# Half of an expert's down product in rounded passes, with GpSimd making the low weights

## The chip, the cores and the metric

The kernel runs on one core of a Trainium2 chip. The metric is the device time of one execution in microseconds. Five engines work side by side, each through its own instructions in order: TensorE (PE; its weight loads are shown as PEld), VectorE (DVE), ScalarE (ACT), GpSimd (POOL) and SyncE (SP), which issues transfers. They wait for each other by semaphores.

## The reference, cut to what matters

The whole is a decoder block over 2048 tokens and 16 meta tokens: projections, a convolution branch, attention, a merge, and then a mixture of 64 experts. Each token goes to the best of eight groups, and there to the best two of eight experts. The change touches only the experts' products:

```
def expert_block(args):
    xb, e = args
    hb = jax.nn.silu(xb @ w_gate[e]) * (xb @ w_up[e])   # 1024 -> 256, twice
    return hb @ w_down[e]                               # 256 -> 1024
```

All of it is float32. The sum over a token's two experts, weighted, is added to the token's row.

## The kernel before

The stages run one after the other: projection, attention, merge, route, experts. The last is the one at hand (`stage_experts`, from L2647). It treats one *job* per expert: up to 128 tokens that chose it, and a few further jobs at the end for experts with more (`over_further_jobs`). The order is written out by hand: each engine has a `step(n, ...)` that names its work in step n, and 63 steps follow each other (`over_first_jobs`).

Two ways of multiplying are in use. A plain float32 matmul (`down`, L2992) reads both operands as they are. A rounded product (`pair_matmuls`, L90) splits each operand into a high part, rounded to the type float32r, and a low part, the difference; three matmuls (high by high, high by low, low by high) go into the same sum. Gate and up are rounded products; the down product is plain, two halves of 512 columns with two blocks of 128 rows each.

Step n, engine by engine:

- SyncE: waits until the down product of job n-1 or so has left a room (`down_done`), loads down weights (L2637), then gate and up weights two megabytes at a time (L2633) once the low half that used their room is done (`gu_lo_ready`). There are three rooms for gate and up, and three for down.
- GpSimd: gathers the rows of a later job (L2863), gathers what was summed so far (L2875), waits until an earlier scatter has landed, and scatters the sum of job n-2 (L2889).
- TensorE: turns the scaled rows of job n+1 (L2951), gate and up of job n in two halves (L92 to L94) with the turning of the hidden rows of job n-1 between them (L2979), and last the down product of job n-1 (L2992).
- ScalarE: SiLU of job n-1 (L3047), the high part of the rows of job n+1 (L3041), the high weights of job n+1 in two halves (L2610), with the copy of the turned hidden rows of job n-1 between them (L3052).
- VectorE: hidden times up (L3123), the sum of job n-2 (L3138), the low part of the rows of job n+1 (L3111), the scaling of the rows of job n+2 (L3101), and the two low halves of gate and up of job n+1 (L2615).

Another place matters for the prediction: in the projection stage GpSimd splits weights (L407, L409) while VectorE runs a chain of 32 taps for each block of the convolution (L827).

Of the kernel before, what the change touches and what calls it, by code (L numbers as in the profile page):

```python
# [23 lines left out]
F32R = mybir.dt.float32r  # L24
# [1786 lines left out]
def stage_route(nc, x, norm2_g, w_group, b_group, w_router, b_router,  # L1811
# [9 lines left out]
    with ExitStack() as ctx:  # L1821
# [122 lines left out]
        def _(sp):  # L1944
# [33 lines left out]
            for e in range(2):  # L1978
                first_weights.load_gate_up(sp, e, expert_of(e))
                first_weights.load_down(sp, room_of(e), expert_of(e))  # L1980
            wait(sp, h_done, NT)
            first_weights.load_gate_up(sp, 2, expert_of(2))
# [172 lines left out]
        def _(act):  # L2155
# [47 lines left out]
            def split_first(n):  # L2203
                wait(act, first_weights.gate_up_loaded[n], 32)
                wait(act, h_done, NT)
                for half in range(2):
                    first_weights.split_high(nc, n, half)
# [316 lines left out]

class ExpertWeights:
# [7 lines left out]
    def __init__(self, ctx, nc, w_gate, w_up, w_down):  # L2533
# [9 lines left out]
                 for r, at in enumerate((self.DOWN0, self.DOWN1, self.DOWN2))]  # L2543
        self.high = [place(nc, at, f"weights_high{b}", [P, DC, 2, DE], F32R)
# [90 lines left out]

    def load_down(self, eng, b, e):
        eng.dma_start(self.down_rooms[b], self.sources[2][e].rearrange("(p c) n -> p c n", c=DE // P))\  # L2637
           .then_inc(self.down_loaded[b], 16)
# [8 lines left out]
def stage_experts(nc, weights, rows_d, table_d, jobs_d, out):  # L2647
# [11 lines left out]
    with ExitStack() as ctx:  # L2659
# [12 lines left out]
        scaled = sb(weights.OWN + 24576, "scaled", [P, 2, D])  # L2672
# [5 lines left out]
        hidden = sb(weights.FRONT + 1024, "hidden", [P, 2, DE])  # L2678
        hT = sb(weights.FRONT + 3072, "hT", [P, 2, HC, P])
# [39 lines left out]
        hT_ready = sem("hT_ready")  # L2719
        down_done = sem("down_done")  # L2720
# [9 lines left out]
        table_rows = table_d.rearrange("(r e) o -> r e o", e=EXPERTS)  # L2730

# [66 lines left out]
        def _(sp):  # L2798
            def load_gate_up(n):
                wait(sp, gu_lo_ready, (n - 3) * 2 + 6)  # L2800
                weights.load_gate_up(sp, n % 3, expert_of(n))
# [12 lines left out]
            load_gate_up(3)  # L2814
            wait(sp, weights.scattered, 32 * NT)
            sp.dma_start(whole[:, :, :], spread(table_rows[0:P, :, :])).then_inc(whole_loaded, 16)
            load_gate_up(4)
# [34 lines left out]
        def _(pool):  # L2852
# [67 lines left out]
            over_first_jobs(step, gather_further)  # L2920
            count = counts[0]
# [18 lines left out]
        def _(pe):  # L2940
# [5 lines left out]
            def turn_rows(n, b, q):  # L2946
                pe.wait_ge(rows_scaled, n + 1)
                pe.wait_ge(x_lo_ready, n + 1)
                by_chunk = scaled[:, b, :].rearrange("t (p c) -> t c p", c=DC)
# [24 lines left out]
            def turn_hidden(n, b):  # L2974

                pe.wait_ge(hidden_ready, n + 2)
                by_chunk = hidden[:, b, :].rearrange("t (p c) -> t c p", c=HC)
# [4 lines left out]
            def down(n, b, q):  # L2982
# [46 lines left out]
        def _(act):  # L3029
            act.sem_inc(hidden_ready, 1)  # L3030

            def high_gate_up(n, b, q, half):
                if half == 0:
                    wait(act, gu_loaded[raw_room(n, b)], times_raw_loaded(n, b, q) * 32)
                    wait(act, gu_done, n + 1)
                weights.split_high(nc, n, half)
# [24 lines left out]
            def step(n, b, q, before, after):  # L3061
# [15 lines left out]
            gate(EXPERTS - 2, 0)  # L3077
            take_hidden(EXPERTS - 2, 0)
# [9 lines left out]
        def _(dve):  # L3088
# [7 lines left out]
            def scale_rows(n, b, q):  # L3096
                r = room(n, b)
                wait(dve, rows_loaded[r], times_loaded(n, b, q) * 16)
                wait(dve, x_turned, n + 1)
                entry = table[:, n, :] if isinstance(n, int) and n < EXPERTS else from_row[:, b, :]  # L3100
                nc.vector.scalar_tensor_tensor(out=scaled[:, b, :], in0=rows[:, rows_room(n, b), :],  # L3101
# [18 lines left out]
            def times_up(n, b):  # L3120
                wait(dve, silu_ready, n + 1)
                wait(dve, hidden_turned, n + 1)
                nc.vector.tensor_tensor(hidden[:, b, :], silu[:, :], gu_bank[:, b, DE:2 * DE], ALU.mult)\  # L3123
                  .then_inc(hidden_ready, 1)

# [60 lines left out]
            def step(n, b, q, before, after):  # L3186
# [6 lines left out]
                if after >= 1:  # L3193
# [5 lines left out]
                    lower_gate_up(n + 1, 1 - b, 0)  # L3199
                    lower_gate_up(n + 1, 1 - b, 1)  # L3200
# [23 lines left out]
            times_up(EXPERTS - 2, 0)  # L3224
            with dve.If(count > 0):
# [86 lines left out]
```

## Time and profile before

| | us |
|---|---|
| median of three timed runs | 2536.58 (2535.61 to 2536.63) |
| profiled execution | 2528.12 |
| span of the profiled execution | 2526.4 |
| TensorE busy (share of the span) | 2427.0 (96%) |
| VectorE busy | 1869.4 (74%) |
| ScalarE busy | 1078.1 (43%) |
| GpSimd busy | 592.3 (23%) |

The page gives each engine's busy time; the shares are means over stages with different limits, so the stage is read from narrower windows. A timeline row gives start and duration in us, engine, line, operation, output and inputs, shape, and in brackets the idle time before it with what ended it. Several equal instructions in a row are merged into one (x2, x8).

### The profile page before, as it was taken

To read this page: it belongs to the slowest core of one execution; us is meant where nothing else is said; L and a number is where in the kernel's file an instruction comes from. 1 tells how busy PE (TensorE), PEld (TensorE's weight loads), DVE (VectorE), ACT (ScalarE), POOL (GpSimd) and SP (SyncE) were. 2 spreads that over 40 slices of the span, in tenths; PEclk is the share of its full clock that TensorE was granted. 3 is DMA by queue.
4 is the path that set the end of the run, shared out by engine and by line. 5 is a ranking of instruction groups with operands and counts; after the bars stand their busy time and mean duration, and the time that the engine had idled before them with its cause. 6 is when DMAs were issued, how large, how long until landed. Compare 5 with 4: busy or idle time off the path is not lost. (4 is left out here: it accounts for less than half of the span.)

```text
span 2526.4 us, 33363 instructions
## 1 busy us (share of the span) xinstructions
PE 2427.0 (96%) x12160; PEld 1997.2 (79%) x12160; DVE 1869.4 (74%) x2438; ACT 1078.1 (43%) x1583; POOL 592.3 (23%) x614
## 2 busy tenths in 40 slices
PE   6999999999999999999997999999699999999998
PEld 6898898999997878889896777777577777776664
DVE  7699999799512058889897875566688888887773
ACT  6101001455322158878885322232355555555440
POOL 1222122111111122223220001011543543223322
PEclk9999999999999999999999999999799999999999
DMA  5111112223235153344624787436499999999986
GB/s 178 42 59 50 59 59 75 84 85 126 85 131 162 50 153 102 102 118 117 170 87 127 209 245 250 167 138 247 163 347 343 377 376 368 371 373 370 353 319 206
DMA packets 180706, 470.02 MB, mean 186 GB/s; under 512 B 33877, under 2 KB 105011, under 8 KB 145980
## 3 DMA queue, kind: packets, MB, share of 16 engines
q1 hardware_dynamic: 133634, 371.81, 43.0%
q0 software_dynamic: 31120, 49.48, 5.8%
q10 hardware_dynamic: 15794, 46.67, 4.8%
q8 instruction: 95, 1.56, 0.3%
q14 instruction: 63, 0.52, 0.1%
HBM read 408.82 MB, written 118.29 MB: 209 GB/s over the span
## 5 line engine op out<-in xcount | busy, mean ns | idle before, releaser
L92 PE MATMUL project_bank<-project_xnT_hi,project_w_hi 128*128 128x412 f32 (+2 forms) x1312 | 485.2, 370 | 0.8 <-DVE project_work L814 0.7
L93 PE MATMUL project_bank<-project_xnT_lo,project_w_hi 128*128 128x412 f32 (+2 forms) x1312 | 484.3, 369 | 0.0
L94 PE MATMUL project_bank<-project_xnT_hi,project_w_lo 128*128 128x412 f32 (+2 forms) x1312 | 482.3, 368 | 0.0
L827 DVE SCALAR_TENSOR_TENSOR project_work<-project_work,project_taps 128x2048 f32<-128x2048 f32 x128 | 335.3, 2620 | 4.5
L92 PEld LDWEIGHTS project_bank<-project_xnT_hi,project_w_hi 128*128 128x128 f32 x1312 | 247.6, 189 | 26.4 <-issue 1.6
L94 PEld LDWEIGHTS project_bank<-project_xnT_hi,project_w_lo 128*128 128x128 f32 x1312 | 247.8, 189 | 22.8
L93 PEld LDWEIGHTS project_bank<-project_xnT_lo,project_w_hi 128*128 128x128 f32 x1312 | 247.5, 189 | 23.1
L2992 PE MATMUL experts_y_bank<-weights_down,experts_hT 128*128 128x512 f32 x544 | 245.7, 594 | 7.1 <-issue 6.3
L1384 DVE TENSOR_TENSOR attend_pT<-attend_t_bank,attend_pT 128x512 fp32r<-128x512 f32 (+3 forms) x352 | 213.8, 613 | 21.4 <-ACT attend_pT L1317 20.9
L1250 PE MATMUL attend_o_bank<-attend_pT,attend_values 128*128 128x256 f32 x1216 | 225.1, 304 | 4.6 <-DVE attend_pT L1384 4.6
L92 PE MATMUL experts_gu_bank<-weights_high,experts_xT_hi 128*128 128x512 f32 x512 | 214.3, 419 | 3.5 <-DVE experts_xT_lo L3111 2.5
L1317 ACT ACTIVATE attend_pT<-attend_t_bank 128x512 fp32r<-128x512 f32 (+3 forms) x352 | 184.5, 540 | 76.2 <-PE attend_t_bank L1236 74.1
L610 ACT ACTIVATE project_work<-project_bank,project_params 128x512 f32<-128x512 f32 x64 | 44.1, 690 | 392.3 <-PE project_bank L94 392.2
L407 POOL CAST project_w_hi<-project_w_raw 128x1024 fp32r<-128x1024 f32 x34 | 44.7, 1315 | 672.7 <-PE project_bank L94 658.5
L94 PE MATMUL experts_gu_bank<-weights_high,experts_xT_lo 128*128 128x512 f32 x512 | 202.2, 395 | 0.0
L93 PE MATMUL experts_gu_bank<-weights_low,experts_xT_hi 128*128 128x512 f32 x512 | 202.1, 395 | 0.0
L1236 PE MATMUL attend_t_bank<-first_ident,attend_probs 128*128 128x128 f32 x1216 | 190.8, 273 | 3.4 <-DVE attend_pT L1384 3.0
L2615 DVE TENSOR_TENSOR weights_low<-weights_room,weights_high 128x2048 fp32r<-128x2048 f32 x85 | 190.8, 2285 | 3.6 <-ACT weights_high L2610 3.6
L2992 PEld LDWEIGHTS experts_y_bank<-weights_down,experts_hT 128*128 128x128 f32 x544 | 101.7, 190 | 115.4 <-issue 110.1
L2610 ACT ACTIVATE weights_high<-weights_room 128x2048 fp32r<-128x2048 f32 x86 | 164.1, 1911 | 32.9 <-DMA weights_room<-in_w_up_dram 32.5
L1250 PEld LDWEIGHTS attend_o_bank<-attend_pT,attend_values 128*128 128x128 f32 x1216 | 167.7, 190 | 7.5 <-DVE attend_pT L1384 6.5
L1236 PEld LDWEIGHTS attend_t_bank<-first_ident,attend_probs 128*128 128x128 f32 x1216 | 148.4, 140 | 31.2 <-issue 8.5
(378 smaller groups left out, 4682.5 us busy)
## 6 DMA issues: line engine op xcount, KB each, us to landing
weights_down<-in_w_down_dram SPq DMA_DIRECT2D x68, 1024.0 KB, 14.9
weights_room<-in_w_gate_dram SPq DMA_DIRECT2D x45, 1024.0 KB, 10.0
weights_room<-in_w_up_dram SPq DMA_DIRECT2D x45, 1024.0 KB, 20.6
weights_third<-in_w_gate_dram SPq DMA_DIRECT2D x23, 1024.0 KB, 9.8
weights_third<-in_w_up_dram SPq DMA_DIRECT2D x23, 1024.0 KB, 19.8
project_w_raw<-in_w_in_dram SPq DMA_DIRECT2D x36, 512.0 KB, 4.4
qk_d<-project_work SPq DMA_DIRECT2D x16, 1032.0 KB, 5.4
gate_d<-project_work ACTq DMA_DIRECT2D x16, 1024.0 KB, 4.1
```

The lines of the kernel that those rows point to most:

```text
L92: pe.matmul(out, lhs[0], rhs[0], start=first, stop=False)
L93: pe.matmul(out, lhs[0], rhs[1], start=False, stop=False)
L94: return pe.matmul(out, lhs[1], rhs[0], start=False, stop=last)
L407: nc.gpsimd.tensor_copy(w_hi[:, b, :, 0:width], w_raw[:, b, :, 0:width]).then_inc(w_hi_ready, 1)
L827: nc.vector.scalar_tensor_tensor(out=work[:, 2, 0:SEQ], in0=work[:, 1, META - 1 + q:META - 1 + q + SEQ], scalar=taps[:, bass.ds(ct, 1), q] ...
L1236: m = nc.tensor.transpose(t_bank[:, j % 3, (t % 4) * P:(t % 4 + 1) * P], probs[:, u % BUF, t * P:(t + 1) * P], ident[:, :])
L1250: m = nc.tensor.matmul(out, values[:, h, t, :], pT[:, j % (LAG + 1), t % 4].rearrange("p k q -> p (k q)"), start=t == 0, stop=t == last)
L1317: nc.scalar.activation(pT[:, j % (LAG + 1), 0:n, 0, :], t_bank[:, j % 3, 0:n * P].rearrange("p (t q) -> p t q", q=P), ACT.Copy)\
L1384: nc.vector.tensor_tensor(pT[:, j % (LAG + 1), 0:n, 1, :], t_bank[:, j % 3, 0:n * P].rearrange("p (t q) -> p t q", q=P), raw(pT[:, j % (LA ...
L2610: nc.scalar.activation(self.high[n % 2][:, cut, :, :].rearrange("p c k n -> p k c n"), self.gate_up_rooms[n % 3][:, :, cut, :], ACT.Copy)\
L2615: eng.tensor_tensor(self.low[n % 2][:, cut, :, :].rearrange("p c k n -> p k c n"), self.gate_up_rooms[n % 3][:, :, cut, :], raw(self.high[ ...
L2992: m = nc.tensor.matmul(y_bank[:, b, half, :], hT[:, b, c, :], down_raw[r][:, c, cols], start=c == 0, stop=c == HC - 1)
```

## The change

- The down product of jobs 0 to 62 keeps its first 512 columns plain; the second 512 columns become a rounded product of three matmuls for each of the two blocks.
- For this ScalarE makes the high part of half the down weights (`high_down`) and of the turned hidden rows (in `take_hidden`, before the plain copy); VectorE makes the low part of the hidden rows (`lower_hidden`), between its two low halves of gate and up; GpSimd makes the low part of the down weights in their own room (`lower_down`), at the end of its step.
- TensorE waits for both low parts between the two halves of the down product.
- To make room, the scaled rows, the hidden rows and the turned hidden rows have one buffer each instead of two, with waits that are one job later.
- Gate and up are loaded in four transfers of half the size: the first halves before the down load, the second halves after it, each when its own low half is done; ScalarE waits for each half by itself, in the route stage too.

```diff
+    def load_gate_up_half(self, eng, n, e, half):
+        cut = slice(DC // 2 * half, DC // 2 * (half + 1))
+        loaded = (self.gate_up_loaded, self.out_loaded)[half][n % 3]
+        for k, w in enumerate(self.sources[0:2]):
+            eng.dma_start(self.gate_up_rooms[n % 3][:, k, cut, :], w[e].rearrange("(p c) n -> p c n", c=DC)[:, cut, :])\
+               .then_inc(loaded, 16)
...
         def _(sp):
-            def load_gate_up(n):
-                wait(sp, gu_lo_ready, (n - 3) * 2 + 6)
-                weights.load_gate_up(sp, n % 3, expert_of(n))
+            def load_gate_up_half(n, half):
+                wait(sp, gu_lo_ready, (n - 3) * 2 + (5 + half))
+                weights.load_gate_up_half(sp, n, expert_of(n), half)
...
             for n in range(5, EXPERTS):
+                load_gate_up_half(n, 0)
                 load_down(n - 2, n % 2, expert_of(n - 2))
-                load_gate_up(n)
+                load_gate_up_half(n, 1)
...
+            def lower_down(n):
+                wait(pool, down_hi_ready, SPLIT_BASE + n + 1)
+                nc.gpsimd.tensor_tensor(weights.down_low[room_of(n)], split_columns(n), raw(down_hi[:, :, :]),
+                                        ALU.subtract).then_inc(down_lo_ready, 1)
...
                 if before >= 2:
                     scatter(n - 2, b)
+                if before >= 1:
+                    lower_down(n - 1)
...
-                for half in range(2):
+                halved = isinstance(n, int) and n < EXPERTS - 1
+                for half in range(1 if halved else 2):
                     cols = slice(512 * half, 512 * (half + 1))
                     for c in range(HC):
-                        m = nc.tensor.matmul(y_bank[:, b, half, :], hT[:, b, c, :], down_raw[r][:, c, cols],
+                        m = nc.tensor.matmul(y_bank[:, b, half, :], hT[:, c, :], down_raw[r][:, c, cols],
                                              start=c == 0, stop=c == HC - 1)
+                if halved:
+                    pe.wait_ge(hT_lo_ready, HALVED_BASE + n + 1)
+                    pe.wait_ge(down_lo_ready, SPLIT_BASE + n + 1)
+                    for c in range(HC):
+                        m = pair_matmuls(nc.tensor, y_bank[:, b, 1, :], (hT_hi[:, c, :], hT_lo[:, c, :]),
+                                         (down_hi[:, c, :], weights.down_low[room_of(n)][:, c, :]),
+                                         c == 0, c == HC - 1)
...
             def take_hidden(n, b):
                 wait(act, hidden_turned, n + 3)
-                wait(act, down_done, n + 1)
-                nc.scalar.activation(hT[:, b, :, :], gu_bank[:, b, 0:DE].rearrange("p (c t) -> p c t", t=P),
+                wait(act, down_done, n + 2)
+                if isinstance(n, int) and n < EXPERTS - 1:
+                    nc.scalar.activation(hT_hi[:, :, :], gu_bank[:, b, 0:DE].rearrange("p (c t) -> p c t", t=P),
+                                         ACT.Copy)
+                nc.scalar.activation(hT[:, :, :], gu_bank[:, b, 0:DE].rearrange("p (c t) -> p c t", t=P),
                                      ACT.Copy).then_inc(hT_ready, 1)
+
+            def high_down(n):
+                wait(act, down_loaded[room_of(n)], uses_of_room(n) * 16)
+                wait(act, down_done, n + 2)
+                nc.scalar.activation(down_hi[:, :, :], split_columns(n), ACT.Copy).then_inc(down_hi_ready, 1)
...
                 if after >= 1:
                     high_x(n + 1, 1 - b)
+                if before >= 1:
+                    high_down(n - 1)
...
+            def lower_hidden(n):
+                wait(dve, hT_ready, n + 1)
+                nc.vector.tensor_tensor(hT_lo[:, :, :], hT[:, :, :], raw(hT_hi[:, :, :]), ALU.subtract)\
+                  .then_inc(hT_lo_ready, 1)
...
                     lower_gate_up(n + 1, 1 - b, 0)
+                    if before >= 1:
+                        lower_hidden(n - 1)
                     lower_gate_up(n + 1, 1 - b, 1)
```

## Rows read from the trace of the kernel before

**Rows 1.** Table by stage: us, busy us (instructions) of five engines, PEclk, DMA, GB/s.
```profile
2000.00:2100.00 100.00, 100.00 (x419) 70.86 (x418) 83.37 (x60) 53.81 (x49) 45.30 (x29) 1.00 0.96 372
...
2300.00:2400.00 100.00, 96.41 (x391) 65.91 (x390) 78.57 (x56) 50.69 (x48) 31.25 (x29) 1.00 0.93 360
```

**Rows 2.** Timeline of SyncE's issues of down weights: 61 such rows, three shown.
```profile
1830.88 0.33 SPq L2637 DMA_DIRECT2D weights_down<-in_w_down_dram  x1
...
2295.78 0.33 SPq L2637 DMA_DIRECT2D weights_down<-in_w_down_dram  x1
...
2446.39 0.34 SPq L2637 DMA_DIRECT2D weights_down<-in_w_down_dram  x1
```

**Rows 3.** Timeline of TensorE in one job.
```profile
2006.61 0.39 PE L93 MATMUL experts_gu_bank<-weights_low,experts_xT_hi 128*128 128x512 f32 x1
...
2009.17 3.60 PE L2992 MATMUL experts_y_bank<-weights_down,experts_hT 128*128 128x512 f32 x8
...
2012.60 1.04 PE L2951 MATMUL experts_x_bank<-route_ident,experts_scaled 128*128 128x128 f32 x8
```

**Rows 4.** Timeline of VectorE in the same job.
```profile
2002.70 1.28 DVE L3138 SCALAR_TENSOR_TENSOR experts_y_sb<-experts_y_bank,experts_whole,experts_rows 128x1024 f32<-128x1024 f32 x1 [1.02 <-PE experts_y_bank L2992]
2004.63 1.23 DVE L3111 TENSOR_TENSOR experts_xT_lo<-experts_x_bank,experts_xT_hi 128x1024 fp32r<-128x1024 f32 x1 [0.65 <-ACT experts_xT_hi L3041]
2005.77 1.33 DVE L3101 SCALAR_TENSOR_TENSOR experts_scaled<-experts_rows,experts_table,weights_gain 128x1024 f32<-128x1024 f32 x1
2007.03 4.48 DVE L2615 TENSOR_TENSOR weights_low<-weights_third,weights_high 128x2048 fp32r<-128x2048 f32 x2
2011.43 0.41 DVE L3123 TENSOR_TENSOR experts_hidden<-experts_silu,experts_gu_bank 128x256 f32<-128x256 f32 x1
2012.80 1.28 DVE L3138 SCALAR_TENSOR_TENSOR experts_y_sb<-experts_y_bank,experts_whole,experts_rows 128x1024 f32<-128x1024 f32 x1 [0.96 <-PE experts_y_bank L2992]
```

**Rows 5.** Timeline of ScalarE and GpSimd in that job and the next.
```profile
2003.57 1.03 ACT L3041 ACTIVATE experts_xT_hi<-experts_x_bank 128x1024 fp32r<-128x1024 f32 x1 [3.92 <-PE experts_x_bank L2951]
2004.49 1.91 ACT L2610 ACTIVATE weights_high<-weights_third 128x2048 fp32r<-128x2048 f32 x1
2005.85 1.01 POOL L2889 DMA_INDIRECT out_dram<-experts_y_sb,experts_table  x1 [3.64 <-DMA out_dram<-experts_y_sb,experts_table]
2006.57 0.39 ACT L3052 ACTIVATE experts_hT<-experts_gu_bank 128x256 f32<-128x256 f32 x1 [0.17 <-PE experts_gu_bank L2979]
2007.17 3.03 POOL L2863 DMA_INDIRECT experts_rows<-rows_d,experts_table  x1 [0.30 <-DVE experts_scaled L3101]
...
2010.50 1.87 POOL L2875 DMA_INDIRECT experts_rows<-out_dram,experts_whole  x1 [0.30 <-issue]
...
2016.83 1.20 POOL L2863 DMA_INDIRECT experts_rows<-rows_d,experts_table  x1 [0.31 <-issue]
```

**Rows 6.** Lines L827 and L409 (ns min/median/max), and timeline rows of VectorE and GpSimd.
```profile
L827 DVE SCALAR_TENSOR_TENSOR project_work<-project_work,project_taps x128: 2350/2352/4385, 93.6 to 448.2; 128x2048 f32<-128x2048 f32 x128
...
L409 POOL TENSOR_TENSOR project_w_lo<-project_w_raw,project_w_hi x34: 2387/2622/4336, 70.1 to 856.5; 128x1024 fp32r<-128x1024 f32 x34
...
115.71 4.33 POOL L409 TENSOR_TENSOR project_w_lo<-project_w_raw,project_w_hi 128x1024 fp32r<-128x1024 f32 x1
117.81 4.38 DVE L827 SCALAR_TENSOR_TENSOR project_work<-project_work,project_taps 128x2048 f32<-128x2048 f32 x1
...
1780.69 4.53 POOL L2615 TENSOR_TENSOR weights_low<-weights_room,weights_high 128x2048 fp32r<-128x2048 f32 x1
1783.27 0.31 DVE L2414 TENSOR_TENSOR route_logit<-route_r_bank,route_r_row 128x144 f32<-128x144 f32 x1 [3.84 <-PE route_r_bank L2090]
```

**Rows 7.** Waits of 2300 to 2400 us; queues at 2000 to 2100 us, then at 1600 to 1700.
```profile
ACT weights_high L2610 <- DMA weights_room<-in_w_up_dram: 19.6, 7, 4.2
...
q1 hardware_dynamic: 4299, 31.32, 78.7%
q0 software_dynamic: 4061, 5.79, 16.6%
...
q1 hardware_dynamic: 2016, 7.34, 21.4%
```

More of the change, by code:

```diff
@@ L1978, in _ @@
             for e in range(2):
-                first_weights.load_gate_up(sp, e, expert_of(e))
+                for half in range(2):
+                    first_weights.load_gate_up_half(sp, e, expert_of(e), half)
                 first_weights.load_down(sp, room_of(e), expert_of(e))
             wait(sp, h_done, NT)
-            first_weights.load_gate_up(sp, 2, expert_of(2))
+            for half in range(2):
+                first_weights.load_gate_up_half(sp, 2, expert_of(2), half)
             wait(sp, h_ready, NT + 2)
@@ L2203, in split_first @@
             def split_first(n):
-                wait(act, first_weights.gate_up_loaded[n], 32)
                 wait(act, h_done, NT)
                 for half in range(2):
+                    first_weights.wait_gate_up_half(wait, act, n, half)
                     first_weights.split_high(nc, n, half)
@@ L2543, in __init__ @@
                  for r, at in enumerate((self.DOWN0, self.DOWN1, self.DOWN2))]
+        self.down_low = [place(nc, at, f"weights_down_low{r}", [P, DE // P, D], F32R)[:, :, 512:D]
+                         for r, at in enumerate((self.DOWN0, self.DOWN1, self.DOWN2))]
         self.high = [place(nc, at, f"weights_high{b}", [P, DC, 2, DE], F32R)
@@ L2634, in load_gate_up, with wait_gate_up_half @@
                .then_inc(self.gate_up_loaded[r], 16)
+    def load_gate_up_half(self, eng, n, e, half):
[4 more added lines that the diff above has]
+               .then_inc(loaded, 16)
+    def wait_gate_up_half(self, wait, eng, n, half):
+        if half == 0:
+            wait(eng, self.gate_up_loaded[n % 3], (n // 3 + 1) * 32)
+        else:
+            wait(eng, self.out_loaded[n % 3], OUT_LOADS + (n // 3 + 1) * 32)
     def load_down(self, eng, b, e):
@@ L2671, in stage_experts @@
         rows, table, ident = weights.rows, weights.table, weights.ident
-        scaled = sb(weights.OWN + 24576, "scaled", [P, 2, D])
+        scaled = sb(weights.OWN + 24576, "scaled", [P, D])
+        down_hi = sb(weights.OWN + 28672, "down_hi", [P, HC, 512], F32R)
         xT_hi = sb(weights.OWN + 32768, "xT_hi", [P, 2, DC, P], F32R)
@@ L2677, in stage_experts @@
         silu = sb(weights.FRONT, "silu", [P, DE])
-        hidden = sb(weights.FRONT + 1024, "hidden", [P, 2, DE])
-        hT = sb(weights.FRONT + 3072, "hT", [P, 2, HC, P])
+        hidden = sb(weights.FRONT + 1024, "hidden", [P, DE])
+        hT = sb(weights.FRONT + 2048, "hT", [P, HC, P])
+        hT_hi = sb(weights.FRONT + 3072, "hT_hi", [P, HC, P], F32R)
+        hT_lo = sb(weights.FRONT + 4096, "hT_lo", [P, HC, P], F32R)
         whole = sb(weights.BEHIND_DOWN, "whole", [P, EXPERTS, ENTRY], I32)
@@ L2719, in stage_experts @@
         hT_ready = sem("hT_ready")
+        hT_lo_ready, down_hi_ready, down_lo_ready = (weights.merged_hi_ready, weights.out_hi_ready,
+                                                     weights.out_lo_ready)
+        HALVED_BASE, SPLIT_BASE = NT, DC + 1
         down_done = sem("down_done")
@@ L2813, in _ @@
             wait(sp, rows_loaded[room_of(0)], 16)
-            load_gate_up(3)
+            for half in range(2):
+                load_gate_up_half(3, half)
             wait(sp, weights.scattered, 32 * NT)
             sp.dma_start(whole[:, :, :], spread(table_rows[0:P, :, :])).then_inc(whole_loaded, 16)
-            load_gate_up(4)
+            for half in range(2):
+                load_gate_up_half(4, half)
             for n in range(5, EXPERTS):
+                load_gate_up_half(n, 0)
                 load_down(n - 2, n % 2, expert_of(n - 2))
-                load_gate_up(n)
+                load_gate_up_half(n, 1)
                 if n == FIRST_LIST:
@@ L2948, in turn_rows @@
                 pe.wait_ge(x_lo_ready, n + 1)
-                by_chunk = scaled[:, b, :].rearrange("t (p c) -> t c p", c=DC)
+                by_chunk = scaled[:, :].rearrange("t (p c) -> t c p", c=DC)
                 for c in range(DC):
@@ L2976, in turn_hidden @@
                 pe.wait_ge(hidden_ready, n + 2)
-                by_chunk = hidden[:, b, :].rearrange("t (p c) -> t c p", c=HC)
+                by_chunk = hidden[:, :].rearrange("t (p c) -> t c p", c=HC)
                 for c in range(HC):
@@ L3032, in high_gate_up @@
             def high_gate_up(n, b, q, half):
+                weights.wait_gate_up_half(wait, act, n, half)
                 if half == 0:
-                    wait(act, gu_loaded[raw_room(n, b)], times_raw_loaded(n, b, q) * 32)
                     wait(act, gu_done, n + 1)
@@ L3077, in _ @@
             gate(EXPERTS - 2, 0)
+            high_down(EXPERTS - 2)
             take_hidden(EXPERTS - 2, 0)
@@ L3098, in scale_rows @@
                 wait(dve, rows_loaded[r], times_loaded(n, b, q) * 16)
-                wait(dve, x_turned, n + 1)
+                wait(dve, x_turned, n + 2)
                 entry = table[:, n, :] if isinstance(n, int) and n < EXPERTS else from_row[:, b, :]
-                nc.vector.scalar_tensor_tensor(out=scaled[:, b, :], in0=rows[:, rows_room(n, b), :],
+                nc.vector.scalar_tensor_tensor(out=scaled[:, :], in0=rows[:, rows_room(n, b), :],
                                                scalar=entry[:, 2:3].bitcast(F32), in1=weights.gain[:, :],
```

9 lines of the change are left out of this document (7 added, 2 removed).

## The prediction

> **What bounds the kernel now.** I read the page first for the engines' shares over time, then a table by stage, then one steady job of the experts' stage engine by engine, then the loads, and last every place where GpSimd and VectorE compute at once. The change touches only the experts' stage, from about 1805 us on, so the stage's table comes before the averages.
>
> In the steady part TensorE is busy all the time (100.00 of 100 us) at a granted clock of 1.00, and VectorE 83.37; the 16 DMA engines are busy 0.96 of the time. Between 2300 and 2400 us TensorE falls to 96.41 [rows 1]. The reader is to see two limits close together: TensorE sets the pace, and the loads are almost as slow.
>
> The pace itself is read from the load of the down weights, which SyncE issues the moment a down product has finished: 1830.88 us to 2295.78 us holds 46 jobs of 10.106 us, and from there to 2446.39 us there are 14 jobs of 10.758 us [rows 2]. In that second part ScalarE waits for weights (19.6 us in 100 for two of the three rooms) [rows 7]: there the loads set the pace.
>
> Inside one job, TensorE's down product is 8 passes (its four fp32 matmuls show as two passes each) from 2009.17 to 2012.60 us, 3.43 us or 0.429 us a pass. A rounded matmul of the same 128x512 shape takes 0.233 us (11 of them from 2006.61 to 2009.17) [rows 3]. VectorE's job runs from 2002.70 to 2012.80 us, 10.10 us, with idle time of 0.65 and 0.96 us in it: 8.49 us of work, 1.61 us of slack [rows 4].
>
> **The change part by part.** All times are of the profiled execution, 2528.12 us (span 2526.4). The three timed runs have a median of 2536.58 us, 8.5 us more; I add the difference that I work out to that median.
>
> *TensorE, the halved down product.* Half 0 keeps 4 of the 8 passes, 1.715 us. Half 1 becomes 2 x 3 rounded matmuls at 0.233 us, 1.40 us instead of 1.715. Gain 0.32 us a job; TensorE's own job would be 9.79 us. Over the 60 jobs counted above that is 19 us, if TensorE stayed the limit.
>
> *ScalarE.* New are the rounding of half the down weights (128x1024; the nearest row is the same size from PSUM, 1.03 us) and a second copy of the turned hidden rows (128x256, 0.39 us) [rows 5]. ScalarE is busy some 54 us in 100, so 5.4 us a job become 6.8: hidden by its wait for the next turned rows, 3.92 us in each job [rows 5]. The rounding stands in front of the first half of the next job's high weights, which move from about 1.9 to 3.0 us after the down product's end; VectorE starts on that half only at 4.4 us (2007.03 against 2002.5, one job before 2012.60), so nothing is late by it. If VectorE came earlier, it would cost at most that 1.0 us.
>
> *VectorE, the low part of the hidden rows.* One 128x256 subtraction. The row of that size takes 0.41 us [rows 4]; back to back, instructions overlap by 0.08 us, so 0.33 us. Both inputs lie in SBUF.
>
> *GpSimd, the low part of the down weights.* One 128x1024 subtraction, both inputs in SBUF; the same form took 2.387 us at the shortest [rows 6]. GpSimd has the time: it is busy under half. What matters is what this does to VectorE. In the first stage, GpSimd's subtraction of this very size ran beside VectorE's chain of 128x2048 operations, which also read two SBUF operands. The GpSimd instruction that started at 115.71 us lasted 4.33 us instead of 2.39: it stood until VectorE's instruction ended at 117.78. Then VectorE's next, started at 117.81, lasted 4.38 us instead of 2.352, until GpSimd had finished and 2.35 us more. The two took turns; VectorE lost 2.03 us. An operation with one operand in PSUM is not held up: at 1783.27 us, inside GpSimd's 4.53 us, such a one took 0.31 us [rows 6].
>
> Would the two meet in the new kernel? Count from the end of a down product (0). ScalarE has the turned rows rounded at 2.0 us, then the down weights at 3.0, and only then may GpSimd begin. In its order it also stands behind the scatter of the sum, which waits for VectorE's sum (over at 1.4 us at the earliest; 3.3 us in the job shown, 2005.85 against 2002.5, since the scatter before must have landed) and issues for 1.0 us [rows 5]. So GpSimd asks at about 3.1 to 4.6 us. VectorE meanwhile does the sum and the low part of the rows, both with one operand in PSUM, until 3.2 us, and then until 8.8 us only operations with two SBUF operands: scaling 1.26 us and the two low halves of gate and up, 4.48 us [rows 4]. TensorE needs the result by about 8.3 us (2009.17 plus half 0's 1.715). So they meet in every job, and since VectorE's sequence is without gaps there, it loses about 2.03 us each time.
>
> VectorE's job is then 8.49 + 0.33 + 2.03 = 10.85 us. That is more than TensorE's 9.79 and uses up all 1.61 us of slack: VectorE becomes the limit. The waits that TensorE gains (for the low hidden rows, which VectorE makes after the first low half) are part of this: TensorE stands in the middle of the down product until about 9.0 us (3.2 + 1.2 + 2.03 + 2.24 + 0.33), with the next turn of rows queued behind it. Bounds for the loss: nothing, if the two never met, and 2.39 us, if no part of GpSimd's instruction overlapped. I take 2.03, from the row that shows the same pair; the whole 2.39 is rival 3.
>
> *Loads by halves.* A half of gate or up has rows of 4 KB instead of 8 KB, and each half is asked for as soon as its own low half is done; the first now goes ahead of the down load, some 4 us earlier than today. SyncE issues five loads a job instead of three; its queue idles between jobs. DMA work today: 78.7% + 16.6% of 10.11 us is 9.63 us a job. The queue moved 31.32 MB in 78.7 us there, 398 GB/s while busy; with 4 KB rows in the stage before it moved 7.34 MB in 21.4 us, 343 GB/s [rows 7]. If that held for the 2 MB of gate and up in each job (5.3 us), they would take 0.85 us more: 10.5 us a job at the worst, nothing at the best. Under 10.85 both are hidden; with a faster job they would not be. The larger lead can give at most the wait for weights at the end, 0.65 us in each of 14 jobs, 9 us, and that only where the job itself falls under 10.76.
>
> *At nothing:* the single buffers for scaled rows, hidden rows and turned hidden rows wait for the transposition or the down product just before, which the same engines have already waited for at that point; ScalarE's wait for the down weights comes some 3.7 us earlier than TensorE's did, and they are issued more than two jobs ahead. If one of these were late, the job would grow by that time.
>
> **Sum.** 60 jobs x 10.85 us = 651 us instead of 464.9 + 150.6 = 615.5 us: +35.5 us. I leave the first two jobs, and the five further lists after 2446 us, as they are. 2536.6 + 35 = 2572 us. Its own range: VectorE's job between 10.5 us (a loss of 1.7 us, partly beside PSUM operations) and 11.05 us (a loss of 2.23, halfway to the whole instruction): +14 to +48 us, 2551 to 2584 us.
>
> **Rivals.**
> 1. *No meeting, TensorE stays the limit.* If GpSimd falls beside VectorE's PSUM operations and idle time, or delays only itself, VectorE has 8.82 us and the job is TensorE's 9.79 us, provided that the loads keep up: 60 x 9.79 = 587 us, -28 us, 2508 us; at a load pace of 10.0 us, -15 us, 2521 us. It decides from the point at which GpSimd asks: before 3.2 us with a short operation, or after VectorE's last low half began (about 6.6 us). For it speaks that some of the first stage's 34 subtractions ran undisturbed (2.387 us at the shortest, median 2.622) [rows 6]; against it, that both of its gates here (rounding, scatter) open at 3 to 4.6 us. 0.19.
> 2. *Loads take the gain.* VectorE is not held, but the loads, already at 0.96, need about 10.2 us a job: 612 us, -3 us, no change. 0.08.
> 3. *The whole instruction is lost.* VectorE waits from the start of GpSimd's subtraction to its end: 8.49 + 0.33 + 2.39 = 11.21 us a job, 60 x 11.21 = 673 us, +57 us, 2594 us. For it: nothing in the rows says that the next pair would overlap by as much. Against it: 2.03 us in the row [rows 6]. 0.11. The Trainium skill (SBUF — State Buffer, "Who interferes with whom") says it in this form: a VectorE instruction with two SBUF inputs and a GpSimd instruction that reads SBUF exclude each other, and the second stands until the first has finished. The trace agrees that they exclude each other, and shows 0.36 us less.
> 4. *GpSimd is the limit too.* Its own DMA instructions last 3.03 and 1.87 us instead of 1.20 when they start beside VectorE's low halves [rows 5]. Scatter 1.0, subtraction 4.3, gathers 3.0 and 1.9, four gaps of 0.3: 11.4 us a job, +68 us, 2605 us. Against it: with short gathers (1.2 us each) it has 8.9 us. 0.11.
>
> **How the numbers follow.** The forecast has 0.51, rival 1 0.19, rival 2 0.08, rivals 3 and 4 0.11 each. A measurement of this kernel can tell about 0.2% (5 us) from no change. Slower: 0.73 (the forecast, rivals 3 and 4); same: 0.08; faster: 0.19. The range runs from 2521 us, which takes in the weaker end of rival 1, to 2604 us.
>
> **What would show it.** Right: VectorE's first low half after the scaling (or the scaling itself) lasts about 4.3 instead of 2.28 us in each job; VectorE is busy without gaps; TensorE waits in the middle of the down product for VectorE; down loads are issued 10.85 us apart throughout, with no late slowing. Wrong: VectorE's instructions keep their lengths while GpSimd subtracts, or TensorE stays at 100% with 9.8 us between the down loads. The rounded half itself is confirmed by six passes at 0.23 us.

## The result and the profile after

The changed kernel takes 2618.53 us (median of 4 runs, 2615.96 to 2619.62); the kernel before, on the same chip, 2536.1 us (4 runs, 2528.7 to 2536.63). The ratio on record is 1.0338 (95% interval 1.032 to 1.0356, which holds the 1.0325 of the two medians): slower by 82 us, where 35.5 were forecast, and above the stated range (2604).

First the table by stage of the changed kernel (columns as in [rows 1]: us; busy us and instructions of PE, PEld, DVE, ACT, POOL; PEclk; DMA share; GB/s).

```profile
2000.00:2100.00 100.00, 87.18 (x385) 65.13 (x386) 99.67 (x63) 55.04 (x60) 62.13 (x35) 1.00 0.92 327
...
2300.00:2400.00 100.00, 85.92 (x376) 63.15 (x375) 100.00 (x63) 52.70 (x60) 60.39 (x34) 1.00 0.91 325
```

VectorE has gone from 83.37 to 99.67 and 100.00 of 100 us, TensorE from 100.00 to 87.18, at the same granted clock of 1.00. The transfers carry less than before (327 GB/s, not 372), and the late stretch looks like the early one. Only one engine has no idle time left, and it is VectorE.

Next the pace, read as in [rows 2] from SyncE's loads of the down weights; 61 rows from the first to the last shown.

```profile
1834.92 0.33 SPq L2657 DMA_DIRECT2D weights_down<-in_w_down_dram  x1
...
2106.82 0.33 SPq L2657 DMA_DIRECT2D weights_down<-in_w_down_dram  x1
2118.46 0.33 SPq L2657 DMA_DIRECT2D weights_down<-in_w_down_dram  x1
...
2537.82 0.34 SPq L2657 DMA_DIRECT2D weights_down<-in_w_down_dram  x1
```

A steady job is 11.65 us (2106.82 to 2118.46 is one), not 10.106 and then 10.758. The 60 jobs take 702.9 us instead of 615.5, 87.4 us more; the first of these loads is issued 4.0 us later; what follows the last is as long as before (2617.9 - 2537.8 = 80.1 us, before 2526.4 - 2446.4 = 80.0). The span's 91.5 us are accounted for; they are more than the 82 us between the medians because the profiled execution of before (2528.12 us) lies 8 us under its median.

Now VectorE and GpSimd between two down loads (timeline of the changed kernel: start, us, engine, line, output<-inputs; rows of other engines in between are left out, but for ScalarE's rounding).

```profile
2107.20 0.41 DVE L3183 TENSOR_TENSOR experts_hidden<-experts_silu,experts_gu_bank 128x256 f32<-128x256 f32 x1
2107.53 1.27 DVE L3203 SCALAR_TENSOR_TENSOR experts_y_sb<-experts_y_bank,experts_whole,experts_rows 128x1024 f32<-128x1024 f32 x1
...
2108.64 1.05 ACT L3110 ACTIVATE experts_down_hi<-weights_down 128x1024 fp32r<-128x1024 f32 x1
2108.78 1.22 DVE L3171 TENSOR_TENSOR experts_xT_lo<-experts_x_bank,experts_xT_hi 128x1024 fp32r<-128x1024 f32 x1
...
2109.63 1.01 POOL L2922 DMA_INDIRECT out_dram<-experts_y_sb,experts_table  x1 [4.03 <-DVE experts_y_sb L3203]
2109.92 4.26 DVE L3161 SCALAR_TENSOR_TENSOR experts_scaled<-experts_rows,experts_table,weights_gain 128x1024 f32<-128x1024 f32 x1
2110.67 2.42 POOL L2934 TENSOR_TENSOR weights_down_low<-weights_down,experts_down_hi 128x1024 fp32r<-128x1024 f32 x1
...
2113.24 1.84 POOL L2896 DMA_INDIRECT experts_rows<-rows_d,experts_table  x1 [0.16 <-issue]
...
2114.10 2.28 DVE L2622 TENSOR_TENSOR weights_low<-weights_third,weights_high 128x2048 fp32r<-128x2048 f32 x1
2115.39 1.86 POOL L2908 DMA_INDIRECT experts_rows<-out_dram,experts_whole  x1 [0.31 <-issue]
2116.30 0.41 DVE L3188 TENSOR_TENSOR experts_hT_lo<-experts_hT,experts_hT_hi 128x256 fp32r<-128x256 f32 x1
2116.64 2.28 DVE L2622 TENSOR_TENSOR weights_low<-weights_third,weights_high 128x2048 fp32r<-128x2048 f32 x1
...
2116.77 0.50 PE L92 MATMUL experts_y_bank<-experts_down_hi,experts_hT_hi 128*128 128x512 f32 x1 [1.56 <-DVE experts_hT_lo L3188]
```

Against [rows 4], one old instruction is longer and one is new. The scaling takes 4.26 us instead of 1.33 (1.28 is its median before), and the low part of the hidden rows (L3188) is added; everything else kept its length. The scaling starts at 2109.92 and ends 1.09 us after GpSimd's subtraction (2113.09), so it stood for 3.17 us: 0.75 us before the subtraction began, while GpSimd was still issuing the scatter, and all of its 2.42 us. TensorE waits 1.56 us for the low hidden rows in the middle of the down product. The first row of the next fence shows that 4.26 us is the median of all 64 scalings (ns, min/median/max).

```profile
L3161 DVE SCALAR_TENSOR_TENSOR experts_scaled<-experts_rows,experts_table,weights_gain x64: 1262/4260/4281, 1807.0 to 2529.3; 128x1024 f32<-128x1024 f32 x64
...
L2934 POOL TENSOR_TENSOR weights_down_low<-weights_down,experts_down_hi x63: 2402/2422/7392, 1826.2 to 2551.8; 128x1024 fp32r<-128x1024 f32 x63
```

The scatter alone does not hold the scaling: in the kernel before, a scatter (L2889) from 2015.51 to 2016.52 us lay over a scaling from 2015.88, which took 1.27 us.

```profile
2015.51 1.01 POOL L2889 DMA_INDIRECT out_dram<-experts_y_sb,experts_table  x1 [3.14 <-DMA out_dram<-experts_y_sb,experts_table]
2015.88 1.27 DVE L3101 SCALAR_TENSOR_TENSOR experts_scaled<-experts_rows,experts_table,weights_gain 128x1024 f32<-128x1024 f32 x1
```

### The profile page after: what moved, and what is told of

The parts are those of the page before. It is cut to its first block and busy times, and to the rows that moved or that the text cites. A ratio compares the mean times of both kernels' runs of the same rounds, so it can differ in the third digit from the quotient of the medians.

```text
span 2617.9 us, 34129 instructions
## 1 busy us (share of the span) xinstructions
PE 2427.1 (93%) x12286; PEld 2021.7 (77%) x12286; DVE 2063.2 (79%) x2501; ACT 1141.6 (44%) x1709; POOL 791.5 (30%) x677
## 5 line engine op out<-in xcount | busy, mean ns | idle before, releaser
L827 DVE SCALAR_TENSOR_TENSOR project_work<-project_work,project_taps 128x2048 f32<-128x2048 f32 x128 | 335.3, 2620 | 4.5
L3161 DVE SCALAR_TENSOR_TENSOR experts_scaled<-experts_rows,experts_table,weights_gain 128x1024 f32<-128x1024 f32 x64 | 254.5, 3976 | 1.7 <-DMA experts_rows<-rows_d,experts_table 1.7
L3090 ACT ACTIVATE experts_xT_hi<-experts_x_bank 128x1024 fp32r<-128x1024 f32 x64 | 65.7, 1026 | 342.7 <-PE experts_x_bank L2992 342.7
L2622 DVE TENSOR_TENSOR weights_low<-weights_room,weights_high 128x2048 fp32r<-128x2048 f32 x85 | 198.0, 2331 | 1.9 <-ACT weights_high L2617 1.9
```

The lines of the kernel that those rows point to most:

```text
L827: nc.vector.scalar_tensor_tensor(out=work[:, 2, 0:SEQ], in0=work[:, 1, META - 1 + q:META - 1 + q + SEQ], scalar=taps[:, bass.ds(ct, 1), q] ...
L2622: eng.tensor_tensor(self.low[n % 2][:, cut, :, :].rearrange("p c k n -> p k c n"), self.gate_up_rooms[n % 3][:, :, cut, :], raw(self.high[ ...
L3161: nc.vector.scalar_tensor_tensor(out=scaled[:, :], in0=rows[:, rows_room(n, b), :], scalar=entry[:, 2:3].bitcast(F32), in1=weights.gain[:, :],
```

## The experiments

The disputed point was why the scaling stands for longer than the subtraction lasts. Two theories: the subtraction, its inputs ready (the rounding ended at 2109.69), holds VectorE off already while it queues behind the scatter; or the running subtraction costs VectorE that much wherever it lies. Beside it stood the question what the halved down product would be worth without GpSimd.

**GpSimd writes and doesn't read.** The subtraction becomes a fill with zeros, so the low part of half of the down weights is left out of the result. Waits and order stay.

```
-                nc.gpsimd.tensor_tensor(weights.down_low[room_of(n)], split_columns(n), raw(down_hi[:, :, :]),
-                                        ALU.subtract).then_inc(down_lo_ready, 1)
+                nc.gpsimd.memset(raw(weights.down_low[room_of(n)]), 0.0).then_inc(down_lo_ready, 1)
```

> GpSimd fills the low half of the down weights with zeros (a write, nothing read) instead of subtracting; the low part of these weights is left out of the product. Theory A (VectorE stands for the read access that GpSimd's subtraction has claimed): the scaling falls from 4.26 to 1.28 us, VectorE has 8.8 us a job, and the job is TensorE's 9.8 us or what the loads allow, up to 10.3: 2505 to 2545 us. Theory B (the loads in 4 KB rows are what holds the job): stays near 11.6 us a job, 2615 us.

Measured: 2529.76 us (10 runs), ratio to before 0.9989 (0.9978 to 1.0). Its scaling (ns, min/median/max) and two timeline rows of one job, then its table by stage, and last a wait at 2040 to 2450 us (us in total, times, longest):

```profile
L3160 DVE SCALAR_TENSOR_TENSOR experts_scaled<-experts_rows,experts_table,weights_gain x64: 1266/1275/1305, 1802.1 to 2440.6; 128x1024 f32<-128x1024 f32 x64
...
2012.39 1.27 DVE L3160 SCALAR_TENSOR_TENSOR experts_scaled<-experts_rows,experts_table,weights_gain 128x1024 f32<-128x1024 f32 x1
2012.43 0.97 POOL L2934 MEMSET weights_down_low<- 128x1024 f32 x1
```

```profile
1900.00:2000.00 100.00, 100.00 (x452) 76.88 (x451) 90.02 (x73) 63.90 (x70) 52.68 (x40) 1.00 0.94 356
2000.00:2100.00 100.00, 98.37 (x434) 74.01 (x434) 86.17 (x69) 64.79 (x70) 55.47 (x40) 1.00 0.99 374
```

```profile
ACT experts_down_hi L3109 <- DMA weights_down<-in_w_down_dram: 47.7, 37, 2.6
```

The whole loss goes with GpSimd's reading. TensorE is the limit again at first, with 9.83 us between the down loads (forecast for that case: 9.79); from about 2040 us on, with the DMA engines at 0.97 to 0.99, the jobs take 9.3 to 12.3 us, 10.49 on average, and ScalarE's rounding waits for the down weights in nearly all of them. So even where GpSimd costs VectorE nothing, TensorE's gain is lost again, and the waits seen point to the transfers. The Trainium skill (SBUF — State Buffer, "Who interferes with whom") says that a VectorE instruction with two SBUF inputs contends with GpSimd instructions that read SBUF, not with those that only write it. The trace agrees: the fill lies inside the scaling (the two rows above), takes 0.97 us there (median 0.96), and leaves the scaling at 1.275.

**The subtraction ahead of the scatter.**

```
+                if before >= 1:
+                    lower_down(n - 1)
                 if before >= 2:
                     scatter(n - 2, b)
-                if before >= 1:
-                    lower_down(n - 1)
```

> GpSimd subtracts before the scatter of the sum instead of behind it. Theory A with the claim made while the scatter before it still runs: the subtraction starts 0.9 us earlier, the scaling lasts 3.3 to 3.4 us instead of 4.26, the job 10.75 us, 2560 to 2570 us. Theory C (4.26 us is the subtraction's own cost to VectorE wherever it stands): 4.26 us, 11.65 us a job, 2618 us.

Measured: 2579.99 us (2578.61 to 2582.19), ratio 1.0188 (1.0173 to 1.0204). Timeline of one job, then the waits (us in total, times, longest) of 1900 to 2500 us:

```profile
2107.26 2.42 POOL L2934 TENSOR_TENSOR weights_down_low<-weights_down,experts_down_hi 128x1024 fp32r<-128x1024 f32 x1 [1.64 <-ACT experts_down_hi L3110]
2107.40 3.37 DVE L3161 SCALAR_TENSOR_TENSOR experts_scaled<-experts_rows,experts_table,weights_gain 128x1024 f32<-128x1024 f32 x1
```

```profile
POOL weights_down_low L2934 <- DMA out_dram<-experts_y_sb,experts_table: 68.0, 24, 5.5
```

With nothing ahead of it, the subtraction costs the scaling 2.09 us (3.37 - 1.28), the forecast's 2.03 nearly. In undisturbed stretches the job is 10.73 to 10.76 us; in others the subtraction comes late behind the wait for an earlier scatter's landing (the row of waits), which is why the total is still above the forecast. This run doesn't part the theories alone, since the scatter has moved too.

**A gate between scatter and subtraction.** The order is that of the changed kernel. One word per partition of a new buffer (`gate_word`, whose line is left out here) is filled in between, and the subtraction waits for that; so it can't be ready before the scatter is through.

```
             def lower_down(n):
+                nc.gpsimd.memset(gate_word[:, :], 0.0).then_inc(rows_zeroed, 1)
+                wait(pool, rows_zeroed, n + 2)
                 wait(pool, down_hi_ready, SPLIT_BASE + n + 1)
```

> The changed kernel, but between the scatter and the subtraction GpSimd writes one word per partition and waits for it, so that the subtraction cannot be handed out before the scatter has been issued. Theory A1 (the subtraction claims the read access already while it stands behind the scatter): the scaling runs its 1.28 us, the subtraction stands until it ends, the low half after it lasts about 4.3 us, VectorE loses 2.0 to 2.1 us instead of 3.0, the job is 10.75 us, 2560 to 2580 us. Theory A2 (no claim in the queue: 3 us is what the pair costs at this place): the scaling stays at 4.2 us or the low half takes 5.2, and the time at 2618 us.

Measured: 2573.73 us (2572.85 to 2576.76), ratio 1.0174 (1.0158 to 1.019). Timeline of VectorE and GpSimd in one job, then two of SyncE's down loads:

```profile
2102.11 1.01 POOL L2923 DMA_INDIRECT out_dram<-experts_y_sb,experts_table  x1 [1.48 <-DVE experts_y_sb L3206]
2102.41 1.27 DVE L3164 SCALAR_TENSOR_TENSOR experts_scaled<-experts_rows,experts_table,weights_gain 128x1024 f32<-128x1024 f32 x1
...
2103.12 0.12 POOL L2934 MEMSET experts_gate_word<- 128x1 f32 x1
...
2103.32 2.64 POOL L2937 TENSOR_TENSOR weights_down_low<-weights_down,experts_down_hi 128x1024 fp32r<-128x1024 f32 x1
...
2104.01 4.10 DVE L2622 TENSOR_TENSOR weights_low<-weights_room,weights_high 128x2048 fp32r<-128x2048 f32 x1 [0.34 <-ACT weights_high L2617]
```

```profile
2099.31 0.33 SPq L2657 DMA_DIRECT2D weights_down<-in_w_down_dram  x1
2110.20 0.33 SPq L2657 DMA_DIRECT2D weights_down<-in_w_down_dram  x1
```

An added instruction and an added wait make the kernel some 42 us faster (the version of the next experiment, as slow as the changed kernel, took 2615.7 us beside it). The scaling starts beside the scatter as before the change and takes 1.27 us. Now it is GpSimd that stands (2.64 us), until the scaling ends at 2103.68; then the first low half stands until 2105.96 and lasts 4.10 us instead of 2.28. That is the alternation of [rows 6], and the job is 10.88 us (2099.31 to 2110.20 is one), where the forecast had 10.85. The theory of the queue holds, and the other falls: the same subtraction at the same place costs 2.16 us (1.82 and a wait of 0.34 for ScalarE), not 2.98.

The changed kernel shows both outcomes itself, and where the hold begins. Four rows of one of its jobs, in which the rounding is over at 2087.16:

```profile
2087.38 1.01 POOL L2922 DMA_INDIRECT out_dram<-experts_y_sb,experts_table  x1 [4.33 <-issue]
2087.39 1.27 DVE L3161 SCALAR_TENSOR_TENSOR experts_scaled<-experts_rows,experts_table,weights_gain 128x1024 f32<-128x1024 f32 x1
2088.42 2.52 POOL L2934 TENSOR_TENSOR weights_down_low<-weights_down,experts_down_hi 128x1024 fp32r<-128x1024 f32 x1
2088.99 4.10 DVE L2622 TENSOR_TENSOR weights_low<-weights_room,weights_high 128x2048 fp32r<-128x2048 f32 x1 [0.33 <-ACT weights_high L2617]
```

Here the scaling started 0.01 us after the scatter and wasn't held, though the subtraction's inputs had been ready for 0.23 us, as in the other jobs; the loss of 1.82 us fell on the low half, as with the gate, and the job took 10.89 us. In the changed kernel and in the version of the next experiment together, 113 scalings that start 0.28 to 0.31 us after the scatter take 4.24 to 4.28 us; five that start 0.00 to 0.22 us after it take 1.26 or 1.27, two of them with inputs ready for 1.0 and 2.4 us. With the gate, 57 that start at 0.28 to 0.31 us take 1.27 or 1.28. So ready inputs are not enough: in these rows the queued subtraction holds VectorE off only when the scatter ahead of it has run for a while, somewhere between 0.22 and 0.28 us, and a few hundredths of a microsecond decide which engine stands.

**Whole loads, with GpSimd's subtraction.** The changed kernel with gate and up loaded whole, as before the change.

```
-                load_gate_up_half(n, 0)
                 load_down(n - 2, n % 2, expert_of(n - 2))
-                load_gate_up_half(n, 1)
+                load_gate_up(n)
```

> The changed kernel with gate and up loaded whole again, as before the change. Theory A (VectorE's work and its stand for GpSimd's subtraction set the job): still 11.65 us a job, 2610 to 2622 us. Theory B (part of the loss comes from the loads in 4 KB rows): lower by more than 10 us.

Measured: 2615.7 us, ratio 1.0337 (1.0321 to 1.0353), with 11.65 us a job. The halves have no part in the loss.

**Halved loads alone,** the other way round: the kernel before, with these lines of the change and none of the rest.

> The kernel before with the loads by halves alone. Theory A: the early jobs stay at 10.11 us (TensorE), the late ones keep or lose part of their 0.65 us: 2525 to 2540 us. If 4 KB rows cost what 343 instead of 398 GB/s say, the loads need 10.5 us a job: 2545 to 2560 us. Theory B: 11.6 us a job, 2610 us.

Measured: 2530.51 us, ratio 0.9992 (0.9983 to 1.0001): no change. The queue of the loads at 2100 to 2200 us (packets, MB, share of 16 engines' time), first here and then in the kernel before:

```profile
q1 hardware_dynamic: 7093, 31.04, 82.7%
```

```profile
q1 hardware_dynamic: 4287, 31.20, 79.1%
```

Loaded by halves, nearly the same megabytes cost 82.7 us of the engines' time instead of 79.1: 375 GB/s while busy against 394, or about 0.4 us a job. The earlier start of the first half gains nothing visible against that.

**VectorE makes the low down weights,** after the low hidden rows; GpSimd has nothing new to do.

```
-            def lower_down(n):
-                wait(pool, down_hi_ready, SPLIT_BASE + n + 1)
-                nc.gpsimd.tensor_tensor(...
+            def lower_down(n):
+                wait(dve, down_hi_ready, SPLIT_BASE + n + 1)
+                nc.vector.tensor_tensor(...
...
                         lower_hidden(n - 1)
+                        lower_down(n - 1)
```

> VectorE itself makes the low part of the down weights, after the low hidden rows; GpSimd computes nothing. Theory A: the scaling is 1.28 us, the new subtraction 1.2 us, VectorE 8.49 + 0.33 + 1.15 = 9.97 us a job, so 10.0 to 10.3 us: 2525 to 2550 us, 75 us below the changed kernel although VectorE computes more. Theory B: no gain, 2615 us.

Measured: 2542.14 us (2540.64 to 2544.09), ratio 1.0041 (1.0028 to 1.0054), with 10.28 us a job up to 2204 us and 10.70 on average behind that. VectorE's own subtraction takes 1.22 us (first row; ns, min/median/max), against the 2.98 that GpSimd's costs it. At 10.28 there are two short waits in each job, one of VectorE and one of TensorE (1900 to 2500 us; us in total, times, longest):

```profile
L3185 DVE TENSOR_TENSOR weights_down_low<-weights_down,experts_down_hi x63: 1205/1218/1221, 1828.8 to 2475.2; 128x1024 fp32r<-128x1024 f32 x63
...
DVE weights_low L2622 <- ACT weights_high L2617: 29.6, 56, 2.5
...
PE experts_y_bank L92 <- DVE weights_down_low L3185: 21.0, 55, 1.3
```

**The same, between the scaling and the first low half,** where VectorE waited for ScalarE: first with the halved loads, then with whole ones.

```
+                    if before >= 1:
+                        lower_down(n - 1)
                     lower_gate_up(n + 1, 1 - b, 0)
```

> VectorE makes the low weights, now between the scaling and the first low half of gate and up, where it stood waiting 0.34 us for ScalarE. VectorE's work is 9.97 us a job, TensorE's 9.83; the loads by halves need about 10.2 us (0.98 of the DMA time at 10.1 us). Theory A: 10.0 us early and 10.2 to 10.4 us late: 2522 to 2535 us, no difference from the kernel before, or 5 to 10 us better. Rival (the chain over ScalarE's rounding still sets 10.28 us): 2540 us.

> As the run before this one, with gate and up loaded whole in 8 KB rows. If the 4 KB rows are what costs the loads 0.36 us a job (375 instead of 394 GB/s while busy), the loads need 9.7 to 10.0 us: 10.0 us a job through most of the stage, 2515 to 2530 us. Rival (whole loads come later, ScalarE waits for them): 10.3 us and more in the late jobs, 2530 to 2545 us.

Measured: 2536.45 us, ratio 1.0021 (1.0011 to 1.0031), and 2534.99 us, ratio 1.0016 (1.0007 to 1.0025). Both begin at 9.83 us a job, so what held 10.28 went with the move, and both lose it again, after some 110 and 220 us. With the halved loads ScalarE's rounding waits for the down weights, as in the first experiment (57.9 us, 42 times). Table by stage of the one with whole loads, then three of its waits at 1840 to 2450 us:

```profile
1900.00:2000.00 100.00, 100.00 (x448) 76.09 (x447) 99.82 (x82) 65.61 (x72) 47.80 (x30) 1.00 0.93 362
2000.00:2100.00 100.00, 97.80 (x437) 73.95 (x436) 97.27 (x81) 62.82 (x71) 35.66 (x30) 1.00 0.96 375
...
2300.00:2400.00 100.00, 91.85 (x399) 67.21 (x397) 90.36 (x73) 57.53 (x64) 29.57 (x27) 1.00 0.92 353
```

```profile
POOL out_dram L2917 <- DMA out_dram<-experts_y_sb,experts_table: 328.3, 53, 8.7
...
DVE experts_scaled L3148 <- DMA experts_rows<-rows_d,experts_table: 23.1, 28, 1.5
...
DVE experts_y_sb L3195 <- POOLq L2925: 4.6, 9, 1.4
```

At first TensorE and VectorE are both full (100.00 and 99.82); later neither is, and the scaling waits for rows that GpSimd asks for only behind its wait for a scatter's landing.

**The gather ahead of that wait,** in the last version, and for comparison alone in the kernel before.

```
-                if after == 3:
-                    gather(n + 3, 1 - b)
+                if n == 0:
+                    gather(3, 1)
                 gather_sofar(n)
+                if after == 3 and n + 4 < EXPERTS:
+                    gather(n + 4, b)
```

> The rounded half with the low down weights made by VectorE between the scaling and the first low half, whole loads, and GpSimd asking for the rows of the job after next ahead of its wait for the scatter's landing instead of behind it. In the version without that move the job is 9.83 us for the first 200 us and 10.0 to 11.5 us later, where the scaling waits for the gathered rows (23.1 us in 28 places). Theory (the gather, held back behind the scatter's wait, is what takes the gain of the rounded half later on): those waits go, the job stays at 9.83 to 10.1 us and the kernel takes 2505 to 2522 us. Rival (the loads take it, the DMA engines being at 0.95 and more): the gather's wait is replaced by ScalarE's wait for weights, and the kernel takes 2527 to 2540 us.

> The kernel before with the same earlier gather and nothing else. Its scaling waits 15.0 us in 16 places for gathered rows, and its sum 20.6 us in 17 places for the scatter. If the gather is its late limit: 2515 to 2525 us. If the loads are (ScalarE's wait for weights in 2300 to 2400 us): no change, 2527 to 2537 us. Either way it says how much of what the version above gains belongs to the gather alone.

Measured: 2542.41 us (2537.88 to 2543.96), ratio 1.0042 (1.0026 to 1.0058), and 2529.53 us, ratio 0.9996 (0.9986 to 1.0005). The theory of the gather falls. Waits of the first at 1840 to 2450 us:

```profile
DVE experts_y_sb L3197 <- POOLq L2925: 29.6, 33, 2.1
...
ACT weights_high L2615 <- DMA weights_room<-in_w_up_dram: 14.4, 14, 1.7
ACT weights_high L2615 <- DMA weights_third<-in_w_up_dram: 4.7, 8, 1.1
```

The scaling no longer waits, and in its place the sum waits for scatters to land (29.6 us where it was 4.6) and ScalarE for weights (19.1 us, where no such wait was). Each time another transfer lands late, which fits the rival's view that the DMA engines take the gain. A count fits it too: at 2000 to 2400 us this version moves 145.46 MB, the one without the early gather 145.25 and the kernel before 147.44, so the transfers went no faster in any of the three. A version that moves fewer bytes a job was not tried, so this limit is seen, not isolated. No version that computes the whole beats the kernel before by what can be measured.

## Why the prediction was wrong

**Right, the mechanism.** VectorE has become the limit, busy without gaps; TensorE waits in the middle of the down product for the low hidden rows; the late slowing is gone; the job has the same length throughout. The rounded half is six passes of 0.23 us, and with GpSimd's reading taken out TensorE's job is 9.83 us against the 9.79 worked out. That the two would meet in every job was right as well, and of the places named the scaling it is. That its 4.26 us stands beside the "about 4.3" of the signs is chance: with a loss of 2.03 the scaling would have taken 3.3.

**Wrong, the size of one term.** The step that failed is "GpSimd, the low part of the down weights": the loss of 2.03 us, and with it the bounds, "nothing, if the two never met, and 2.39 us, if no part of GpSimd's instruction overlapped". The scaling lost 2.98 us (4.26 - 1.28). The upper bound assumed that VectorE stands at most while GpSimd's subtraction runs. It stood also while the subtraction was queued, ready, behind the scatter; [rows 6] showed a pair without a transfer instruction ahead of it. (The reading of that pair is slightly off: VectorE's instruction went on for 2.15 us after GpSimd's end, 122.19 - 120.04, not "2.35 us more"; the loss of 2.03 stands.) The gate, which removes only that, brings the job to 10.88 us, where 10.85 were worked out: a loss 0.21 us smaller and a rest 0.15 us smaller about make up for a wait of 0.34 us. That its 2573.7 us meets the forecast's 2572 so closely is in part luck, for beside it the kernel before took 2531.0 us: it is 43 us slower, not 35.5.

The rest of the sum held: the job without the scaling's loss is 11.65 - 2.98 = 8.67 us, where 8.49 + 0.33 = 8.82 were taken (with the two idle gaps gone, two more neighbours overlap by 0.08 us each). Of the 56 us by which the span grew more than the forecast (91.5 - 35.5), 60 x (11.65 - 10.85) = 48 are the longer job (0.95 more lost, 0.15 less for the rest); 4 are irregular jobs, and 4 the later start, which were taken as unchanged. The irregular ones are mainly the first, of 16.55 us: there GpSimd's subtraction lasts 7.39 us, and TensorE waits 5.2 us for it; why it got no turn sooner there is not shown.

**The rivals.** Of the third, the whole instruction lost, the price was still too low: 2.39 us for a loss of 2.98. The fourth gave nearly the right job (11.4 us) for a wrong reason: GpSimd's gathers are longer (1.84 and 1.86 us), as it supposed, but GpSimd is busy 62 us in 100 and waits 4.03 us in the job for VectorE's sum. The second, given 0.08, is what the versions show in which GpSimd doesn't hold VectorE: all end within 0.5% of before. The first (2508 to 2521 us) had 9.79 us right, and no version could keep it. "Loads by halves" cost about 0.4 us of DMA time a job, within the bounds given (nothing to 0.85), and hidden, as said. For ScalarE, "nothing is late by it" was right for the changed kernel; with the gate VectorE comes earlier and does wait 0.34 us for the first half of the high weights, below the 1.0 given for that case. "At nothing" held in the changed kernel as well; with halved loads and VectorE not held, ScalarE's rounding did come to wait for the down weights.

## What to carry to other kernels

Before work is moved to GpSimd because it idles, look at whether its instruction reads SBUF beside VectorE instructions with two SBUF inputs, and don't count VectorE's standing from the start of the GpSimd instruction alone: here it stood from 0.75 us earlier, while that instruction was queued behind a scatter. Here the same subtraction costs VectorE 1.22 us if it does it itself and 2.98 us if GpSimd does it. And where a second resource is at 0.96, price the gain of the first by what the second allows before the edit is made.

## What the runs showed beyond that

- A GpSimd subtraction queued, with its inputs ready, behind an indirect transfer's instruction holds a two-input VectorE instruction off that starts 0.28 us or more after that instruction: 3.17 us of standing for 2.42 us of work. One that starts up to 0.22 us after it goes first, and so does one at 0.28 to 0.31 us with a filled word and a wait in between; then GpSimd stands (2.64 us).
- The two do not always alternate: in the long first job of the changed kernel (subtraction from 1841.00 for 7.39 us) the scaling, both low halves and the low hidden rows ran one behind the other in their usual lengths. How the chip passes the turn is not seen in a trace; only the outcomes are.
- A VectorE instruction that has stood ends sooner after GpSimd's recorded end than its usual length: the scaling 1.09 us instead of 1.28 in the changed kernel, the low half 2.15 instead of 2.28 with the gate. Whether it runs faster or the hold ends before the recorded end is not shown.
- With rows of half the length the load queue moves 375 GB/s while busy instead of 394.
